# Attention: the third round of probability transposes of a step placed behind all of its score products

### What does this kernel compute?

```python
def attend(q, k_all, v_all):
    s = jnp.einsum("bqgrd,bkgd->bgrqk", q, k_all, preferred_element_type=F32) * (HEAD_DIM ** -0.5)
    p = jax.nn.softmax(s, axis=-1).astype(v_all.dtype)
    return jnp.einsum("bgrqk,bkgd->bqgrd", p, v_all)
```

### Which lines change?

In each step the third round of transposes stood between the first score product and the other two. It now stands behind the third one, and ahead of the query round.

```diff
                     scores(s, 0, *TROUND[0])
-                transposes(2)
-                if kind != "tail":
                     scores(s, 1, *TROUND[1])
                     scores(s, 2, *TROUND[2]).then_inc(S["s_ps"], 1)
+                transposes(2)
                 transposes(3)
```

### Where does the old version spend its time?

How to read it: one execution, slowest core, us unless ns; L and a number is a source line. 1 busy time by engine, 2 the same in 40 slices (tenths; PEclk the granted TensorE clock), 3 DMA queues, 4 the chain that set the end, 5 groups by cost and what they waited for, 6 DMA issues and landing times.

```text
span 2530.8 us, 31156 instructions
## 1 busy us (share of the span) xinstructions
PE 2360.5 (93%) x10812; PEld 1832.2 (72%) x10812; DVE 1814.3 (72%) x1566; ACT 1455.5 (58%) x1552; POOL 393.7 (16%) x248
## 2 busy tenths in 40 slices
PE   7998899898999891899999999999999999999997
PEld 2456788356666681788888888888888888888886
DVE  3634544546555437788988888888888888988986
ACT  0413321026666332677777777767767776777774
POOL 0014600205556000010110110110110110110110
PEclk8999899999999995899999999999999999999999
DMA  6854420410000235899999999999999999999995
GB/s 227 292 182 127 119 58 9 172 25 11 1 0 1 100 117 190 305 364 368 384 367 368 381 367 370 382 368 370 376 367 374 382 369 369 378 367 370 381 372 181
DMA packets 326433, 652.38 MB, mean 258 GB/s; under 512 B 14789, under 2 KB 101193, under 8 KB 325676
## 3 DMA queue, kind: packets, MB, share of 16 engines
q1 hardware_dynamic: 318212, 622.97, 69.1%
q0 software_dynamic: 7616, 27.27, 3.7%
q10 hardware_dynamic: 488, 0.42, 0.1%
HBM read 621.26 MB, written 20.97 MB: 254 GB/s over the span
## 4 chain that ended last, share of the span: by engine, by line
issue 67%; PE 18%; POOL 8%; POOLq 4%; DMA 1%; DVE 1%; ACT 1%; DVEq 0%; ACTq 0%; SPq 0%
POOL prob L759 5%; PE psum L211 4%; PE psum L224 3%; PE psum L285 3%; PE psum L287 3%; PE psum L286 3%; POOLq L788 1%; POOL xg L773 1%; POOLq L790 1%; PE psum L835 1%; POOL out L791 1%; POOLq L735 1%; POOL rtmp L733 1%; POOLq L726 0%; DMA wmod<-in_w_mod 0%
## 5 line engine op out<-in xcount | busy, mean ns | idle before, releaser
L1850 DVE TENSOR_TENSOR lring<-wring,hring 128x2048 fp32r<-128x2048 f32 (+1 forms) x528 | 1164.5, 2253 | 172.8 <-ACT hring L1403 172.8
L1403 ACT ACTIVATE hring<-wring 128x2048 fp32r<-128x2048 f32 (+1 forms) x528 | 953.2, 1895 | 17.7 <-PE psum L287 13.5
L285 PE MATMUL psum<-hring,xe_hi 128*128 128x512 f32 (+1 forms) x1408 | 554.1, 394 | 19.8 <-DVE lring L1850 15.0
L287 PE MATMUL psum<-hring,xe_lo 128*128 128x512 f32 (+1 forms) x1408 | 544.6, 387 | 0.0
L286 PE MATMUL psum<-lring,xe_hi 128*128 128x512 f32 (+1 forms) x1408 | 543.4, 386 | 0.0
L285 PEld LDWEIGHTS psum<-hring,xe_hi 128*128 128x128 f32 x1408 | 266.0, 189 | 71.2 <-DVE lring L1850 18.0
L287 PEld LDWEIGHTS psum<-hring,xe_lo 128*128 128x128 f32 x1408 | 265.6, 189 | 51.9
L286 PEld LDWEIGHTS psum<-lring,xe_hi 128*128 128x128 f32 x1408 | 266.5, 189 | 48.6
L285 PE MATMUL psum<-hring,hidT_hi 128*128 128x512 f32 (+1 forms) x704 | 275.1, 391 | 1.4 <-DVE hidT_lo L1864 1.4
L286 PE MATMUL psum<-lring,hidT_hi 128*128 128x512 f32 (+1 forms) x704 | 274.6, 390 | 0.0
L287 PE MATMUL psum<-hring,hidT_lo 128*128 128x512 f32 (+1 forms) x704 | 274.4, 390 | 0.0
(11 more groups left out here) (283 smaller groups left out, 2952.8 us busy)
## 6 DMA issues: line engine op xcount, KB each, us to landing
wring<-in_w_gate SPq DMA_DIRECT2D x160, 1024.0 KB, 9.9
wring<-in_w_up SPq DMA_DIRECT2D x160, 1024.0 KB, 10.7
wring<-in_w_down SPq DMA_DIRECT2D x160, 1024.0 KB, 10.2
wmod<-in_w_mod SPq DMA_DIRECT2D x24, 1024.0 KB, 8.1
wring<-in_w_gate SPq DMA_DIRECT2D x32, 384.0 KB, 7.4
wring<-in_w_up SPq DMA_DIRECT2D x32, 384.0 KB, 8.5
wring<-in_w_down SPq DMA_DIRECT2D x16, 768.0 KB, 10.6
wh<-in_w_in SPq DMA_DIRECT2D x12, 512.0 KB, 4.3
```

The lines of the kernel that those rows point to most:

```text
L285: pe.matmul(ps, hi, w_hi, start=first, stop=False)
L287: return pe.matmul(ps, lo, w_hi, start=False, stop=last)
L1403: act.activation(hring[u % RH][0:r, 0:c], wring[u % RW][0:r, 0:c], ACT.Copy).then_inc(S["hi_ok"], counts(i, u))
L1850: v.tensor_tensor(lring[u % RW][0:r, 0:c], wring[u % RW][0:r, 0:c], hring[u % RH][0:r, 0:c].bitcast(fp32), ALU.subtract).then_inc(S["lo_ok ...
```

### How long did it take before?

| | before |
|---|---|
| median of 3 runs | 2528.32 us (2523.13 to 2538.72) |
| profiled execution | 2532.62 us, span 2530.8 us |
| PE busy, whole span | 2360.5 us (93%) |
| DVE busy | 1814.3 us (72%) |
| ACT busy | 1455.5 us (58%) |
| POOL busy | 393.7 us (16%) |
| from 690 to 750 us: PE, DVE, ACT, POOL busy | 55.62, 33.21, 37.36, 33.77 us |
| granted clock from 690 to 750 us | 0.97 |

### What was predicted before the run?

The prediction took ScalarE to set the pace at 2.41 us a step, the maximum's loop almost as tight. 24 pairs at 0.33 us gave 8 us, with a little for value products 9 us: 2537 us, range 2527 to 2549.

### What happened to the run time?

New time over old: 1.005, so close to no change.

| | before | changed |
|---|---|---|
| median, 20 runs each | 2527.99 us (2520.42 to 2546.17) | 2540.82 us (2534.88 to 2553.58) |
| ratio to before | | 1.005, 95% interval 1.0033 to 1.0066 |
| profiled span | 2530.8 us | 2550.0 us |
| first to last exponential of attention | 575.41 to 814.48: 239.07 us | 580.75 to 831.05: 250.30 us |

The change costs 12.8 us by the medians, 8 to 17 us by the interval. Between the first and the last exponential 11.2 us are lost.

The account below looks back on a forecast made before the run.

Parts of the forecast that it names:

- ScalarE sets the step: Steady attention steps: ScalarE's exponential (1.33 us) and two transpose copies (1.08 us) run without a gap, 2.41 us a step.
- the loop through the maximum has some 0.1 us of slack: Score products, maximum, next exponential: a loop over two steps, almost as tight as ScalarE, with some 0.1 us to spare.
- the maximum gets later, and two steps take 0.3 to 0.35 us more: VectorE copies round three before the maximum, which starts 0.4 us later; less the slack, 0.3 to 0.35 us per pair.
- the second round of the next step waits some 0.2 us for VectorE's copy: The next step's second transpose round waits about 0.2 us for VectorE's round-three copy, mostly hidden by the exponential's wait.
- 48 steps in 24 pairs at 0.33 us, 8 us: Some 48 of the 64 attention steps were to lose time, 24 pairs times 0.33 us, giving 8 us.
- steps with query work are free: Steps carrying query transposes were among those left out of the 48 of 64 steps counted for the loss.
- value products start a little later: Value products start behind the later exponential; this adds a little to the 8 us, making 9 us.
- nothing behind attention absorbs the loss: After attention, nothing was expected to absorb the 9 us lost.
- The way to the other side: Maximum has more slack than shown and third-round stalls on ScalarE's copies go: about 10 of 14.2 us, giving 2518 us.

### Why was the prediction right, and which of its steps were not?

The prediction was 2537 us, 9 us slower; measured were 2540.82 us, 12.8 us slower, inside its range. The main cause of the measured time: the third round of transposes now stands behind the score products, so VectorE copies it later, and that lengthens two closed loops.

- The bank loop: PE has to wait for that copy before the next step's second round may use its PSUM bank. Third round, 0.42 us to the start of the copy, 0.42 us of copy, second round and products make 2.56 us, where a step took 2.35 us.
- The maximum's loop: VectorE takes the maximum behind that copy, and the exponential waits for it. By itself this loop makes two steps 5.01 us, where they took 4.70 us.

Over the 40 ordinary steps of attention (those without query work or value products) that is 105.19 us against 97.09, 8.1 of the 11.2 us lost between the first and the last exponential. 17 of them, right behind query work or value products, lost 3.9 us. In most of these the maximum's loop ends last (three got shorter). With the third round in a room of its own, which takes the bank loop away, they stayed at 45.95 us (45.99 in the changed kernel); with a short maximum they fell to 42.85. The 23 others lost 4.2 us. There the bank loop ends last, save in the first few of the phase: the short maximum left them at 59.54 us (59.20), the room brought 57.33.

- Said: ScalarE sets the step, and the loop through the maximum has some 0.1 us of slack. Wrong. In the old order, with the maximum cut from 1280 to 512 keys and an exponential of the same length that does not use it, a step fell from 2.348 to 2.288 us. The loop through the maximum set it already. In the trace of the kernel before, exponentials start 0.03 to 0.04 us behind the end of their maximum, though ScalarE shows no gap.
- Said: the maximum gets later, and two steps take 0.3 to 0.35 us more. The size was right. With the third round in a room of its own, so that only the late maximum was left, two steps took 5.01 us against 4.70, 0.31 us more, and the 40 ordinary steps lost 6.2 us. But in over half of the 40 steps this loop is not what ends last: at the end of the phase it alone would make a step 2.505 us, not the 2.553 us measured.
- Said: the second round of the next step waits some 0.2 us for VectorE's copy, most of it hidden by the wait for the exponential. This is the step that failed. In those steps that stop (0.32 us at the load of PE) is not hidden; it closes the loop that ends last. With the maximum cut to 0.68 us and this stop left in, the step stayed at 2.553 us. The two waits should have been made two closed loops, and the longer taken. The two do not add up: in a step at the end of the phase, taking the bank wait away gives back 0.05 us, cutting the maximum nothing, and both together bring 2.285 us. Over the 40 steps the bank wait adds 1.9 us to the 6.2 of the late maximum.
- Said: 48 steps in 24 pairs at 0.33 us, 8 us. The measured term is 40 steps at 0.2025 us, 8.1 us. Fewer steps and a larger loss in each came to the same, and that is luck: the late maximum alone is worth 6.2 us, and the bank wait, which the sum left out, fills the rest. That steps with query work are free was right: 41.72 and 41.64 us for 13 of them.
- Said: value products start a little later, 1 us in all. Too small, and for another reason: 3.2 us in one pair of traces and 3.7 in a second, all of it where the lower clock was granted. At the upper level an interval with value products took 11.95 to 11.97 us in both kernels; at its worst it took 14.68 us after the change and 12.55 before. There the lower clock lasted over the first third of the products: 11.12 us for 40 of them against 9.02. PE now waits 0.70 us for the copy made last, right behind an idle stretch of over 2 us, but whether that wait keeps the clock down longer stays open.
- Said: nothing behind attention absorbs the loss. That holds: the profiled spans differ by 19.2 us, more than the 5.3 ahead of attention and the 11.2 in it. In a second pair of traces they differ by 12.2 us, with 12.0 in attention. Of the 12.8 us by the medians, 11.2 to 12.0 are placed by the traces; the rest is within the measurement.
- The way to the other side was that PE's stops on ScalarE's copies go for a gain. They did go for the most part (14.2 to 4.4 us), but they were not what set the step, so nothing was gained.

The Trainium skill (PSUM — Partial Sum Buffer, PSUM bank collisions raise a hardware error) asks that PSUM be guarded by bank and quadrant of partitions, or simply by bank, and not by address. So a half-empty score bank is free for the third round only where VectorE copies ahead of its maximum and ScalarE reads later still. The run that gave the third round this room, at 2531.36 us, kept to this order. No run here shows a collision.

### What carries over to other kernels?

Where a step waits for copies of its own output, write each wait as a closed loop (start, copy, reuse, start again) with the durations of the rows, divide by the steps that it spans, and compare the loops; only the longest counts, and one that lies 0.05 us under it comes up as soon as the first is mended. Which one is the longest can change from one kind of step to the next: here the steps right behind query work went by another loop than the rest. An order on PE that fills its own pauses can cost more than it gives when the engine behind it works in a fixed order: the copy of a late round stands ahead of the maximum that everything else waits for. An engine whose row shows no gaps is not proved to be the limit; a shortened instruction elsewhere tells.

### What did the runs show of the hardware that was not expected?

The same instructions were granted different clocks in different executions, behind idle stretches of the same length. In the changed kernel the first value products behind a split of queries took 11.97 us from exponential to exponential in one trace, with the clock at 1.00, and 12.92 us in another, at the lower level for part of it. PE had idled 2.19 us in the first and 2.20 us in the second, some 3 us before the products. With the third round in a room of its own PE idled 3.04 or 3.05 us right ahead of three such groups of products, and the time rose to 13.33 us at one of them and stayed at 11.94 and 11.95 at the others.

Where the lower clock was granted, it could outlast the idle stretch by far. In both traces of the changed kernel an interval at the value products took 14.68 us, where 12.54 and 12.55 were taken before and 11.95 where the clock stayed at its upper level. PE had idled 2.20 us, then 0.70 us, ahead of it, and the clock stood at 0.50 to 0.58 of full speed (the lower level, 1.2 GHz) from 743 to 750.5 us, though PE was busy without a gap from 745.5 us on. In the kernel before, one idle stretch of 2.56 us was followed by 0.65 and 0.67 over 5 us. What decides how long it lasts is not shown here. The Trainium skill (TensorE: Matmul & The Clock Gate, HAM oscillation — how this bites in real kernels) describes the same pattern, a wait followed by work at the lower clock; the traces here agree in part, since not every such wait was followed by it.
